# The up products of four feed-forward blocks, by seven half-size products in place of eight

### What is the reference?

```python
h = rmsnorm(x, norm)                       # 256 tokens x 1024
y = (silu(h @ wg) * (h @ wu)) @ wd         # wg, wu: 1024 x 2816, wd: 2816 x 1024
x = x + 0.5 * y
```

### Which lines change?

In each of the four blocks the first chunk is done as before. The other ten (`c` = 1 to 10) go through `seven_products`. A chunk's 1024 x 512 weights are seen as 2 x 2 blocks (k halves of four tiles each by gate and up halves of 256 columns), the tokens as 2 x 2 (k halves by token halves of 128), and the result comes from seven half-size block products (Strassen's scheme in Winograd's form) in place of eight. One block product is 8 calls of `mm`: 128x128 weights against 128 tokens. Four PSUM banks are used per chunk, in turn 4 to 7 and 0 to 3.

VectorE makes the sums that the scheme needs: `sum_tokens` once per block (four ops of 512 columns into `V`), `combine` once per chunk (four ops of 1024 columns into `Q`, `K`, `O`, one of them in place in the weight slot), one chunk ahead of TensorE. Partial sums that are needed twice are copied out of PSUM by ScalarE (`KEPT`), and four adds of 256 columns on VectorE build gate and up in `EX`; the factor is applied by two ops of 512 columns, and Silu and the product of gate and up work on 512 columns, once a chunk.

```diff
@@ -505,6 +505,11 @@
...
+COMBINED = [(Q[:, 0:1024], Q[:, 1024:2048], K[:, 0:1024]), (K[:, 1024:2048], O[:, 0:1024], O[:, 1024:2048])]
+TOKEN_SUMS, KEPT = [V[:, i * 512:(i + 1) * 512] for i in range(4)], [V[:, (8 + i) * T:(9 + i) * T] for i in range(4)]
+BY_SEVEN = FT // 2
+seven_at, seven_number = {}, {}
...
+        last_load[0] = (slot, nth)
...
+    def seven_products(name, c):
+        g = sevens[0]
+        sevens[0] += 1
+        w = next_chunk()
+        seven_at[name, c], seven_number[name, c] = last_load[0], g
+        t1, t2, t4 = COMBINED[c % 2]
+        s1, s2, s3, s4 = TOKEN_SUMS
+        common, second, fifth, fourth = [banks.begin(pe, (name, part, c), 4 * (c % 2) + i)
+                                         for i, part in enumerate(("common", "second", "fifth", "fourth"))]
+        def raw(k_half, n_half):
+            return lambda k, m: w[:, (4 * k_half + k) * 512 + n_half * T + m * P:(4 * k_half + k) * 512 + n_half * T + m * P + P]
+        def combined(t):
+            return lambda k, m: t[:, k * T + m * P:k * T + m * P + P]
+        def tokens(t_half, k_half):
+            return lambda k: H[:, (4 * k_half + k) * T + t_half * P:(4 * k_half + k) * T + t_half * P + P]
+        def summed(s):
+            return lambda k: s[:, k * P:(k + 1) * P]
+        def product(b, weights, moving, begins=False, ends=False):
+            for m in range(2):
+                for k in range(4):
+                    ins = mm(PS[b][:, m * P:(m + 1) * P], weights(k, m), moving(k), begins and m == k == 0,
+                             ends and k == 3, True)
+            return ins
+        product(common, raw(0, 0), tokens(0, 0), begins=True).then_inc(sem("products"), 1)
+        if c == 1:
+            pe.wait_ge(sem("tokens_summed"), 4 * (g // (BY_SEVEN - 1) + 1))
+        pe.wait_ge(sem("combined"), 4 * g + 4)
+        product(fifth, combined(t1), summed(s1), begins=True).then_inc(sem("products"), 1)
+        product(second, raw(1, 0), tokens(0, 1), begins=True, ends=True).then_inc(banks.filled[second], 1)
+        pe.wait_ge(sem("kept"), 3 * g + 1)
+        product(common, combined(t2), summed(s2)).then_inc(sem("products"), 1)
+        product(fourth, combined(t4), tokens(1, 1), begins=True, ends=True).then_inc(banks.filled[fourth], 1)
+        pe.wait_ge(sem("kept"), 3 * g + 2)
+        product(fifth, raw(1, 1), summed(s4), ends=True).then_inc(banks.filled[fifth], 1)
+        pe.wait_ge(sem("kept"), 3 * g + 3)
+        product(common, raw(0, 1), summed(s3), ends=True).then_inc(banks.filled[common], 1)
+        end_chunk()
     def swiglu(l, nth):
         name = f"{l}_ffn{nth}"
         begin_norm(f"{l}_n{nth}")
-        between = {0: lambda: late_sums(f"{l}_n{nth}")}
-        if "first" in NORMS[f"{l}_n{nth}"]:
-            between[3] = lambda: first_sums(f"{l}_n{nth}")
-        fm(name, tiles(H, 8), FT // 2, pairs=True, norm=f"{l}_n{nth}", between=between)
+        fm(name, tiles(H, 8), 1, pairs=True, norm=f"{l}_n{nth}", between={0: lambda: late_sums(f"{l}_n{nth}")})
+        for c in range(1, BY_SEVEN):
+            seven_products(name, c)
+            if c == 1 and "first" in NORMS[f"{l}_n{nth}"]:
+                first_sums(f"{l}_n{nth}")
         down(f"{name}_down", tiles(A, FT), before=acted(f"{name}_act"))
-        for j in range(FT):
-            if j == 4 and "first" in NORMS[f"{l}_n{nth}"]:
+        for j in range(2):
+            banks.wait_emptied(act, (name, j))
+            act.activation(TR[:, j * T:(j + 1) * T], EX[:, j * 512:j * 512 + T],
+                           ACT.Silu).then_inc(sem(f"{name}_silu"), 1)
+        def keep(i, b):
+            act.activation(KEPT[i], PS[b][:, 0:T], ACT.Copy).then_inc(sem("kept"), 1)
+        def gate(c):
+            act.wait_ge(sem(f"{name}_scaled"), c)
+            if c >= 2:
+                act.wait_ge(sem(f"{name}_act"), 2 * (c - 1))
+            act.activation(TR[:, (c % 2) * 512:(c % 2 + 1) * 512], EX[:, 0:512], ACT.Silu
+                           ).then_inc(sem(f"{name}_silu"), 1)
+        for c in range(1, BY_SEVEN):
+            g = seven_number[name, c]
+            if c == 2 and "first" in NORMS[f"{l}_n{nth}"]:
                 first_root(f"{l}_n{nth}")
-            banks.wait_emptied(act, (name, j))
-            if j >= 2:
-                act.wait_ge(sem(f"{name}_act"), j - 1)
-            act.activation(TR[:, (j % 2) * T:(j % 2 + 1) * T], EX[:, (j % 2) * 512:(j % 2) * 512 + T],
-                           ACT.Silu).then_inc(sem(f"{name}_silu"), 1)
+            common, _ = banks.of[name, "common", c]
+            fifth, _ = banks.of[name, "fifth", c]
+            act.wait_ge(sem("products"), 3 * g + 1)
+            if c > 1:
+                banks.wait_emptied(act, (name, "second", c - 1))
+            keep(0, common)
+            act.wait_ge(sem("products"), 3 * g + 2)
+            if c > 1:
+                banks.wait_emptied(act, (name, "common", c - 1))
+            keep(1, fifth)
+            if c > 1:
+                gate(c - 1)
+            act.wait_ge(sem("products"), 3 * g + 3)
+            if c > 1:
+                banks.wait_emptied(act, (name, "fifth", c - 1))
+            keep(2, common)
+            copy((name, "fourth", c), KEPT[3], lambda b: PS[b][:, 0:T])
+        gate(BY_SEVEN - 1)
...
+    def sum_tokens():
+        part = lambda t, k: H[:, :].rearrange("p (k t) -> p k t", t=T)[:, 4 * k:4 * k + 4, t * P:(t + 1) * P]
+        s1, s2, s3, s4 = [s.rearrange("p (k t) -> p k t", t=P) for s in TOKEN_SUMS]
+        done = sem("tokens_summed")
+        for dst, a, b, op in ((s1, part(1, 0), part(1, 1), ALU.add), (s2, s1, part(0, 0), ALU.subtract),
+                              (s3, part(0, 0), part(1, 0), ALU.subtract), (s4, part(0, 1), s2, ALU.subtract)):
+            token_steps[0] += 1
+            dve.tensor_tensor(dst, a, b, op).then_inc(done, 1)
+            dve.wait_ge(done, token_steps[0])
+    def combine(name, c):
+        slot, nth = seven_at[name, c]
+        dve.wait_ge(loaded[slot], 16 * (nth + 1))
+        part = lambda k, n: W[slot][:, :].rearrange("p (k n) -> p k n", n=512)[:, 4 * k:4 * k + 4, n * T:(n + 1) * T]
+        t1, t2, t4 = [t.rearrange("p (k n) -> p k n", n=T) for t in COMBINED[c % 2]]
+        done, g = sem("combined"), seven_number[name, c]
+        dve.tensor_tensor(t1, part(0, 1), part(0, 0), ALU.subtract).then_inc(done, 1)
+        dve.tensor_tensor(part(0, 1), part(1, 1), part(0, 1), ALU.subtract).then_inc(done, 1)
+        dve.wait_ge(done, 4 * g + 1)
+        dve.tensor_tensor(t2, part(1, 1), t1, ALU.subtract).then_inc(done, 1)
+        dve.wait_ge(done, 4 * g + 3)
+        dve.tensor_tensor(t4, part(1, 0), t2, ALU.subtract).then_inc(done, 1)
     def swiglu(l, nth, x_part):
         name = f"{l}_ffn{nth}"
-        late_norm(f"{l}_n{nth}", x_part)
-        for j in range(FT + 1):
-            if j == 5 and "first" in NORMS[f"{l}_n{nth}"]:
+        def prepare():
+            norm_done(dve, f"{l}_n{nth}")
+            sum_tokens()
+            combine(name, 1)
+        late_norm(f"{l}_n{nth}", x_part, prepare)
+        for j in range(2):
+            scale_pair((name, j), EX[:, j * 512:j * 512 + 512])
+        for j in range(2):
+            dve.wait_ge(sem(f"{name}_silu"), j + 1)
+            dve.tensor_tensor(tile(A, j), TR[:, j * T:(j + 1) * T], EX[:, j * 512 + T:j * 512 + 2 * T],
+                              ALU.mult).then_inc(sem(f"{name}_act"), 1)
+        by_tile = lambda ap: ap.rearrange("p (m t) -> p m t", m=2)
+        gates, ups = EX[:, 0:512], EX[:, 512:1024]
+        def add(key, kept, dst, t):
+            b, _ = banks.of[key]
+            return dve.tensor_tensor(by_tile(dst)[:, :, t * P:(t + 1) * P], by_tile(PS[b][:, 0:T]), by_tile(kept), ALU.add)
+        for c in range(1, BY_SEVEN):
+            g = seven_number[name, c]
+            if c + 1 < BY_SEVEN:
+                combine(name, c + 1)
+            if c == 3 and "first" in NORMS[f"{l}_n{nth}"]:
                 first_norm(f"{l}_n{nth}")
-            if j < FT:
-                if j >= 2:
-                    dve.wait_ge(sem(f"{name}_act"), j - 1)
-                scale_pair((name, j), EX[:, (j % 2) * 512:(j % 2) * 512 + 512])
-            if j:
-                dve.wait_ge(sem(f"{name}_silu"), j)
-                at = (j - 1) % 2
-                dve.tensor_tensor(tile(A, j - 1), TR[:, at * T:(at + 1) * T], EX[:, at * 512 + T:at * 512 + 2 * T],
-                                  ALU.mult).then_inc(sem(f"{name}_act"), 1)
+            dve.wait_ge(sem(f"{name}_act"), 2 * c)
+            b = banks.wait_filled(dve, (name, "second", c))
+            dve.wait_ge(sem("kept"), 3 * g + 1)
+            add((name, "second", c), KEPT[0], gates, 0).then_inc(banks.emptied[b], 1)
+            b = banks.wait_filled(dve, (name, "fifth", c))
+            dve.wait_ge(sem("kept"), 3 * g + 3)
+            add((name, "fifth", c), KEPT[2], ups, 0).then_inc(banks.emptied[b], 1)
+            b = banks.wait_filled(dve, (name, "common", c))
```

(13 more changed lines are left out.)

### What did one profiled run look like?

One profiled execution on the slowest core, in us unless ns is written; L12 is line 12 of the kernel. 1 busy time (PEld: TensorE's weight loads), 2 busy tenths in 40 slices (PEclk: granted clock), 3 DMA queues, 4 the chain that ended last, 5 costly groups with the idle time before them and its releaser, 6 DMA issues.

```text
span 3193.0 us, 34303 instructions
## 1 busy us (share of the span) xinstructions
PE 3043.2 (95%) x14182; PEld 2185.6 (68%) x14182; DVE 769.7 (24%) x1764; ACT 512.9 (16%) x1014; POOL 12.6 (0%) x21
## 2 busy tenths in 40 slices
PE   8999999999999998998988999999999999999999
PEld 5888888767533433433333888777888888857887
DVE  2132441332211111111111311455210210443210
ACT  2120320121211111111111100132100100132100
POOL 0000000000000000000000000000000000000000
PEclk9999999999999999999999999999999999999999
DMA  7324444422799999999999444532344443522431
GB/s 288 132 106 156 164 156 158 146 94 106 319 428 428 428 428 429 428 429 428 429 428 396 180 156 162 184 146 84 111 158 155 161 154 143 204 93 106 155 142 59
DMA packets 52363, 723.04 MB, mean 226 GB/s; under 512 B 5708, under 2 KB 5836, under 8 KB 8480
## 3 DMA queue, kind: packets, MB, share of 16 engines
q1 hardware_dynamic: 48816, 705.73, 55.4%
q0 software_dynamic: 3440, 15.74, 1.4%
HBM read 720.32 MB, written 1.12 MB: 226 GB/s over the span
## 4 chain that ended last, share of the span: by engine, by line
PE 82%; DMA 15%; ACT 1%; issue 1%; DVE 1%; SPq 0%; ACTq 0%; POOL 0%; DVEq 0%; POOLq 0%
PE ps L521 67%; DMA sb_a<-stream 8%; DMA sb_weights<-stream 7%; PE ps L1217 6%; PE ps L1241 4%; PE ps L1160 2%; PE ps L1195 2%; PE ps L805 1%; ACT sb_k L1676 0%; ACT sb_ex L1466 0%; ACT sb_squares L1466 0%; PE ps L1256 0%; ACT sb_o L1398 0%; PE ps L1185 0%; ACT sb_tr L1398 0%
## 5 line engine op out<-in xcount | busy, mean ns | idle before, releaser
L521 PE MATMUL ps<-sb_h,sb_weights 128*128 128x256 f32 x5328 | 1170.0, 381 | 17.2 <-DMA sb_weights<-stream 11.4
L521 PEld LDWEIGHTS ps<-sb_h,sb_weights 128*128 128x128 f32 x5328 | 1014.3, 191 | 162.1 <-DMA sb_weights<-stream 11.4
L1217 PE MATMUL ps<-sb_weights,sb_k 128*64 128x512 f32 x1792 | 453.5, 595 | 31.4 <-DMA sb_weights<-stream 15.5
L521 PE MATMUL ps<-sb_a,sb_weights 128*128 128x256 f32 x2016 | 437.2, 379 | 1.1 <-DVE sb_a L2041 1.1
L521 PEld LDWEIGHTS ps<-sb_a,sb_weights 128*128 128x128 f32 x2016 | 382.7, 190 | 53.7 <-issue 1.5
L1217 PEld LDWEIGHTS ps<-sb_weights,sb_k 128*64 128x64 f32 x1792 | 146.7, 137 | 295.0 <-issue 276.2
L1241 PE MATMUL ps<-sb_weights,sb_k 128*64 128x512 f32 x768 | 241.5, 635 | 47.5 <-DMA sb_weights<-stream 32.1
L2219 DVE TENSOR_TENSOR sb_v<-ps,sb_small 128x256 f32<-128x256 f32 x128 | 48.3, 419 | 685.0 <-PE ps L1185 685.0
L1241 PEld LDWEIGHTS ps<-sb_weights,sb_k 128*64 128x64 f32 x768 | 74.2, 145 | 191.2 <-issue 191.2
L521 PE MATMUL ps<-sb_o,sb_weights 128*128 128x256 f32 x768 | 174.7, 389 | 9.7 <-ACT sb_o L1398 5.5
L1881 DVE TENSOR_TENSOR sb_ex<-ps,sb_rstd 128x512 f32<-128x512 f32 x88 | 60.8, 691 | 482.6 <-PE ps L521 482.5
(11 more groups left out here) (280 smaller groups left out, 1856.9 us busy)
## 6 DMA issues: line engine op xcount, KB each, us to landing
sb_weights<-stream SPq DMA_DIRECT2D x303, 2048.0 KB, 13.0
sb_a<-stream SPq DMA_DIRECT2D x32, 2048.0 KB, 18.3
sb_a<-tables POOLq DMA_DIRECT2D x2, 2048.0 KB, 17.4
sb_a<-tables POOLq DMA_DIRECT2D x2, 1536.0 KB, 14.9
sb_a<-tables POOLq DMA_DIRECT2D x2, 1024.0 KB, 10.0
sb_h<-mem POOLq DMA_DIRECT2D x2, 1024.0 KB, 6.1
sb_small<-small SPq DMA_DIRECT2D x1, 1305.5 KB, 15.5
sb_x<-x SPq DMA_DIRECT2D x1, 1024.0 KB, 5.0
```

Source lines behind the costliest of these rows:

```text
L521: ins = pe.matmul(out, lhsT, rhs, start=start, stop=stop, skip_group_check=skip)
L1217: ins = pe.matmul(ps[own[e], :], XG[:, k * PAIR + e * LOT:k * PAIR + (e + 1) * LOT], w[e][:, k * 512:(k + 1) * 512], start=k == 0, stop=k ...
```

### How fast was the old version?

| | |
|---|---|
| Time before, median of 3 runs | 3188.81 us (3188.8 to 3189.33) |
| Profiled execution, its time | 3194.76 us |
| Profiled execution, its span | 3193.0 us |
| Granted TensorE clock, mean over the span | 0.986 |
| TensorE matmul / weight load busy | 95% / 68% of the span |
| VectorE / ScalarE busy | 24% / 16% |
| HBM read | 720.32 MB, mean 226 GB/s |

### Did it help?

The edit saved 1.5% of the run time.

The changed kernel takes 3140.13 us (median of 4 runs, 3138.76 to 3141.67), the kernel before 3188.81 on the same chip (4 runs, 3185.0 to 3189.33): ratio 0.985, 95% interval 0.9833 to 0.9867. It is 48.7 us faster, where the forecast had 50.8. A second comparison on one chip (5 and 9 runs) gave 3137.89 against 3187.82, ratio 0.9837 (0.9824 to 0.9851), 49.9 us.

The account below looks back on a forecast made before the run. TensorE was taken as the bound, with matmuls 95% of the span. Forty chunks, each 1.27 us shorter, take 50.8 us off 3188.8, giving 3138 us; eight-in-ten range 3131 to 3160.

Parts of the forecast that it names:

- The price of a record: TensorE, forty chunks: a 128-column record with its own weight load costs 0.112 us, so a chunk takes 12.53 us, not 13.80.
- its loads keep step: TensorE: weight loads keep pace with the 128-column records, from 32 loads in 3.65 us in the expert stage.
- The bound of 0.109 us: TensorE: favorable price limit for a record, from 80 loads in 8.73 us of linear attention; would save 63 us.
- The rule of the Trainium skill: TensorE, short-record rival: 81 ns per 128-column matmul, doubled to an estimated 0.162 us, gives 3362 us; rival's chance 0.04.
- The cover: VectorE: its added work, 8.7 us in 12.5 a chunk, hides behind TensorE, with combinations at 1.23 us each.
- The margin at `combined`: TensorE, after a chunk's first product: VectorE's combinations are ready at 10.6 us, asked for at 14.3, margin 3.7 us.
- The rival of a bound VectorE: At `combined` after the first product: combinations at 3.0 us each make TensorE wait 3.4 us a chunk, 3274 us; chance 0.04.
- The disturbed iteration: `l0_ffn1`, older norm between `combine` for chunk 4 and adds of chunk 3: delay fits by 1.5 us, else a microsecond once.
- The small sums of `first_sums` stand behind chunk 1 as before: `l0_ffn1`, behind chunk 1: the small sums keep their place; no cost was counted for them.
- Waits that are satisfied: TensorE, inside a chunk: an already satisfied wait costs nothing visible, from 16 records in 1.95 us across a bank wait.
- that rival: TensorE, five waiting places a chunk: 0.11 us exposed at each, 22 us in all, 3160 us; chance 0.12 with other partial losses.
- the one by which the gain is lost at the joints: TensorE, joints of the seven products: 0.18 us at each makes 1.27 us a chunk, time stays at 3189 us; chance 0.04.

Follow-up runs that it names:

- the split pieces: The kernel before with each call of the forty chunks split into two of 128 tokens, without the scheme: 3207.04 us, ratio 1.0052.
- at 64 tokens: The kernel before with each call of the forty chunks split into pieces of 64 tokens, 256 records a chunk: 3780.85 us, ratio 1.1857.
- Three more ops: The changed kernel with VectorE's first combination of each chunk computed three times more: 3139.98 us, ratio 0.9851 to the kernel before.
- five more: The changed kernel with VectorE's first combination of each chunk computed five times more, Silu order unchanged: 3252.41 us, ratio 1.0189 to the kernel before.
- moving it: The changed kernel with `first_sums` and `first_root` directly behind `late_sums` and its root, while chunk 0 runs: 3137.8 us, ratio 0.9834 to the kernel before.
- the early Silu: The changed kernel with five more combinations and ScalarE's Silu ahead of its second copy: 3221.95 us, ratio 1.0094 to the kernel before.
- the three kernels with added work: The changed kernel with three more combinations, five more, and five more with Silu ahead of the second copy: 3139.98, 3252.41 and 3221.95 us.

### Why was the prediction right?

**The price of a record.** Taken as 0.1119 us from 16 and 32 records in a row, found 0.1117 over 1008: a chunk 12.51 us in place of 12.53. This was the term on which everything hung, and the split pieces show it without the scheme around it. The step "its loads keep step" is right, but with no room: at 64 tokens a record still takes 0.1117 us. The sum is then 40 x (13.80 - 12.51) = 51.6, less 0.7 for the missed wait, 50.9 us. That this is so near the forecast of 50.8 is partly luck: the record was priced 0.8 us too high in all, and the wait was left out. The medians gave 48.7 and 49.9, which agrees within their intervals (about 5 us either way). The two profiled spans differ by 53.4 us. From the norm's small sums to the down product the four blocks are shorter by 12.2, 13.1, 13.1 and 13.1 us in the traces, 51.4 together; the other 2.0 lie outside them, among them a wait for issue in a later memory stage that was 3.13 us before and 1.53 after.

The bound of 0.109 us was a misreading. Of the 80 loads counted in 8.73 us some only reach over the edges of the stretch. TensorE's timeline of the kernel before gives the starts:

```profile
107.92 0.33 PE L521 MATMUL ps<-sb_q,sb_r 128*128 128x64 f32 x2
108.09 0.44 PE L521 MATMUL ps<-sb_tr,sb_v 128*128 128x128 f32 x2
108.37 0.33 PE L521 MATMUL ps<-sb_q,sb_r 128*128 128x64 f32 x2
108.54 0.39 PE L521 MATMUL ps<-sb_q,sb_a 128*128 128x64 f32 x2
108.76 0.44 PE L521 MATMUL ps<-sb_tr,sb_v 128*128 128x128 f32 x2
109.04 0.33 PE L521 MATMUL ps<-sb_q,sb_r 128*128 128x64 f32 x2
```

Ten records in 1.12 us are 0.112 each, and six of the ten move only 64 columns. The floor could have been read here before any run.

The rule of the Trainium skill, TensorE: Matmul & The Clock Gate, section Back-to-back issue gap, would have given an estimated 3362 us; the 0.1117 us of load and matmul at 128 float32 columns, held for 112.55 us, disagrees with it. The page states its 81 ns without a type, and the doubling for float32 was the prediction's, so what fails is the figure as doubled. That small moving operands lose does hold here, at 64 tokens by far and at 128 by 0.1117 against 0.1079 us; by the estimate above it begins below about 133.

**The cover.** VectorE's combinations cost 1.22 us, blocked access or not, as taken. The margin at `combined` was said to be 3.7 us and is 4.1. At the start of `l0_ffn1` it was said to be 4: the combinations end at 1776.80, TensorE asks at 1780.86. Its busy time is 1024 us and not 1040, since ops in a row overlap by some 0.1 us each. The prediction put the break at 3.7 us of added work. Three more ops of 1.25 us hide and five don't, so the runs place it between 3.75 and 6.25. Its mechanism behind the break was wrong. The rival of a bound VectorE went by the wait alone: for five more it would give 40 x (6.25 - 3.7) = 102 us of waiting. The measured loss of 112 us over the changed kernel is near that by luck: about 80 are VectorE's round, which is longer than the chunk, and about 30 the place of the Silu and the lower clock.

**The disturbed iteration** fits, as forecast: the older norm's ops end at 1820.55, ScalarE's first copy comes at 1821.10 and TensorE asks for it at 1823.30; the trace has no idle time on TensorE there. With the three added ops it no longer fits: 1.86 us for ScalarE's copy and 1.97 for the next combination.

**What was missed.** "The small sums of `first_sums` stand behind chunk 1 as before" took it for free. They stand in bank 3, and chunk 2 needs that bank at once, as it asks for four banks together. Before, a unit asked for one bank only, and TensorE went on 0.44 us after the start of the sums with no idle time (1791.96 to 1792.40). It costs 0.66 us once, shown by moving it.

**Waits that are satisfied** cost nothing at any of the five places of a chunk, so that rival, and the one by which the gain is lost at the joints, fell.

### What carries over to other kernels?

Here a scheme that trades one product in eight for sums paid, as TensorE was the only bound and VectorE had room; what it is worth is records times the price of the short record, so look for a row of that shape first. Below the size at which the stream meets the floor, smaller moving operands give nothing: a second level of the scheme on these chunks, 49 products of 2 calls with 64 tokens, would be 196 records of 0.1117, an estimated 21.9 us a chunk against 12.5. And count the round of the helping engine as well as its margin at the wait. With five more ops VectorE's round was 1.8 us longer than TensorE's 12.51; a chunk grew by 2.0 us with the early Silu and by 2.8 with the late one.

### What did the runs show of the hardware?

In the four blocks of the three kernels with added work, TensorE waited for VectorE's combinations or ScalarE's copies up to 1.86 us fifty times. Behind forty-nine of these waits the 16 records took 2.05 us at most; behind one of 1.84 us (`l1_ffn1`, five more) they took 2.70, at a mean granted clock of 0.74. Of the twenty-six waits of 1.95 to 2.08 us seventeen were followed by a product of 2.55 to 3.68 us, nine were not. All four longer ones (2.86 to 4.50 us) were, by 2.86 to 3.78 us. TensorE's timeline of the five-more kernel with the late Silu, in `l0_ffn2`, has both:

```profile
2358.79 2.05 PE L527 MATMUL ps<-sb_v,sb_k 128*128 128x128 f32 x16 [2.06 <-DVE sb_o L2042]
...
2373.62 3.11 PE L527 MATMUL ps<-sb_v,sb_q 128*128 128x128 f32 x16 [2.06 <-DVE sb_k L2042]
2376.53 2.56 PE L527 MATMUL ps<-sb_h,sb_weights 128*128 128x128 f32 x16
```

What makes the difference between these two is open; the length of the wait alone does not. The float32 record with its own 128x128 weights takes 0.1117 us at 64 as at 128 moving columns. VectorE, busy for 94% of 1800 to 1900 us in the three-more kernel, slowed neither matmuls nor loads: 16 records with no wait ahead took 1.95 us there too.
